# Index scores from un-normalised x, with three weight chunks in the first stage

**Profiler page.** The page is one execution under the profiler, slowest core; times in us unless marked ns, Lnnn a source line. Parts: engine busy times, 40 slices in busy tenths (PEclk is TensorE's granted clock), DMA queues, the critical chain, the costliest instruction groups (busy, mean ns, idle before and its releaser), DMA issues.

```text
span 363.6 us, 6263 instructions; the slowest of 8 cores (361.2 to 363.6 us)
## 1 busy us (share of the span) xinstructions
PE 350.6 (96%) x2481; PEld 326.0 (90%) x2481; DVE 284.6 (78%) x523; ACT 155.9 (43%) x236; POOL 100.1 (28%) x88
## 2 busy tenths in 40 slices
PE   6899999999999989999999999999999999999993
PEld 6688977878999979999988999999999999999983
DVE  1679587899999999999987875413867888886974
ACT  3594528723473315500278883034011112225942
POOL 0000000377799652930092000024001322220000
PEclk9699999999999999999999999999999999999999
DMA  6995520328899972233329533799999999659911
GB/s 136 298 343 177 158 86 0 116 72 277 250 318 342 306 262 96 79 116 117 109 63 297 227 117 108 206 346 328 327 302 311 360 340 341 219 173 293 327 74 60
DMA packets 23681, 77.07 MB, mean 212 GB/s; under 512 B 2786, under 2 KB 4578, under 8 KB 23524
## 3 DMA queue, kind: packets, MB, share of 16 engines
q1 hardware_dynamic: 22032, 73.11, 61.9%
q10 hardware_dynamic: 1620, 3.56, 3.6%
HBM read 73.76 MB, written 0.53 MB: 204 GB/s over the span
## 4 chain that ended last, share of the span: by engine, by line
PE 68%; DVE 21%; ACT 3%; DMA 2%; issue 2%; POOL 2%; SPq 0%; DVEq 0%; ACTq 0%; POOLq 0%
PE pair L539 35%; PE pair L529 9%; PE pair L530 8%; PE pair L531 8%; DVE score L1505 5%; DVE top L1504 4%; DVE rank_out L1525 2%; DMA w_raw<-wts_dram 2%; DVE tie_out L1529 2%; DVE rank_out L1527 2%; PE pair L804 2%; POOL v_st L1352 2%; PE pair L751 1%; PE pair L791 1%; PE pair L643 1%
## 5 line engine op out<-in xcount | busy, mean ns | idle before, releaser
L539 PE MATMUL pair<-hg,w_raw 128*128 128x130 f32 x704 | 79.1, 274 | 0.0
L539 PEld LDWEIGHTS pair<-hg,w_raw 128*128 128x128 f32 x704 | 78.9, 190 | 0.0
L539 PE MATMUL pair<-xo,w_raw 128*128 128x130 f32 (+1 forms) x576 | 66.6, 276 | 0.2 <-ACT v_st L1123 0.2
L539 PEld LDWEIGHTS pair<-xo,w_raw 128*128 128x128 f32 x576 | 65.7, 191 | 0.7 <-ACT v_st L1123 0.4
L438 POOL TENSOR_TENSOR w_lo<-w_raw,w_hi 128x1024 fp32r<-128x1024 f32 x11 | 26.0, 2368 | 63.9 <-ACT w_hi L917 63.9
L1504 DVE MAX8 top<-score 128x8 f32<-128x1024 f32 x32 | 39.2, 1226 | 1.0
L1505 DVE MATCH_REPLACE8 score<-top,score 128x1024 f32<-128x1024 f32 x32 | 38.7, 1208 | 0.0
L529 PE MATMUL pair<-xg,w_hi 128*128 128x512 f32 x80 | 33.2, 416 | 3.2 <-DVE xg L1426 2.9
L530 PE MATMUL pair<-xg,w_hi 128*128 128x512 f32 x80 | 32.3, 404 | 0.0
L531 PE MATMUL pair<-xg,w_lo 128*128 128x512 f32 x80 | 32.2, 402 | 0.0
L917 ACT CAST w_hi<-w_raw 128x1024 fp32r<-128x1024 f32 x29 | 29.6, 1049 | 2.4 <-DMA w_raw<-wts_dram 2.3
(11 more groups left out here) (247 smaller groups left out, 631.6 us busy)
## 6 DMA issues: line engine op xcount, KB each, us to landing
w_raw<-wts_dram SPq DMA_DIRECT2D x125, 512.0 KB, 8.4
x_in<-xT_dram SPq DMA_DIRECT2D x5, 512.0 KB, 11.7
k_st<-k_lo ACTq DMA_DIRECT2D x8, 256.0 KB, 6.3
x_in<-xT_dram SPq DMA_DIRECT2D x6, 256.0 KB, 9.2
w_raw<-wts_dram SPq DMA_DIRECT2D x4, 256.0 KB, 8.9
s_bc<-hs_dram ACTq DMA_DIRECT2D x1, 1024.0 KB, 10.1
x_res<-xT_dram SPq DMA_DIRECT2D x8, 65.0 KB, 3.0
cbias<-cbias_dram SPq DMA_DIRECT2D x1, 512.0 KB, 18.3
```

The costliest lines, as they stand in the source:

```text
L539: last = T.matmul(out, w_raw[s][:, first_block + k], x[:, k, cols], start=k == 0, stop=k == blocks - 1)
```

**Starting point.**

| | before |
|---|---|
| time, median of 2 runs | 365.66 us (365.15 to 366.16) |
| the profiled execution | 365.52 us, span 363.6 us |
| TensorE matmul busy | 350.6 us (96%) |
| VectorE busy | 284.6 us (78%) |
| ScalarE busy | 155.9 us (43%) |
| GpSimd busy | 100.1 us (28%) |
| DMA | 77.07 MB, mean 212 GB/s |

**Computes.**

```python
xn = rms_norm(h, norm_mix_g)                 # (1, 1024, 1024)
q, k, v, iq, ik, iw, ch, cb, cc, gates = split(xn @ w_in)
# 8 heads of 64 for q, k, v and iq; ik is one head of 64; iw has 8 columns
score = einsum('bqhs,bqh->bqs', relu(einsum('bqhd,bsd->bqhs', iq, ik)), iw * 8**-0.5 * 64**-0.5)
top_val, top_idx = top_k(where(causal, score, -inf), 256)
attn = softmax_attention(q, k[top_idx], v[top_idx])
conv = causal_dwconv(cc * ch, conv_w)
g_a, g_c = split(sigmoid(gates + b_gate))
h = h + (g_a * (attn @ w_attn_out) + g_c * ((cb * conv) @ w_conv_out)) @ w_o
gt, val = split(causal_dwconv(rms_norm(h, norm_ffn_g) @ w_up, ffn_conv_w))
return rms_norm(h + (silu(gt) * val) @ w_down, norm_final_g)
```

**Modification.** The index key, the index queries and the index weights are used un-normalised: the head sum is multiplied once by the inverse rms of the key's token, `score` on VectorE and `hs` on GpSimd; the query's own factor is left out, as it does not alter the order of a row's scores. `iq` is split into `iq_hi` and `iq_lo`, the key is held twice (partitions 0 to 63 and 64 to 127), and two heads are multiplied in turn, each by three matmuls of 64 rows. The first stage has a third chunk, the second key chunk, for its first four blocks; the four others follow one after each pair of heads. The first pieces of the three chunks are one block (64 KB). The warm-up has 4 plain and 22 wide matmuls. The additions to `hs` move from VectorE to ScalarE and GpSimd, with a bias of their own.

```diff
-EARLY_HALVES = [(C_IK, 0), (C_KEY[0], 0), (C_IK, 1), (C_KEY[0], 1)]
-HALF_BLOCKS = [slice(0, 4), slice(4, 8)]
+EARLY = [C_IK, C_KEY[0], C_KEY[1]]
+PIECES = [slice(0, 1), slice(1, 4), slice(4, 8)]
+EARLY_PIECES = [(c, n) for n in range(3) for c in EARLY]
...
-    o = ["ik", ("k", 0), ("w", C_IQ), "ssq", ("w", C_IQ + 1), ("w", C_IQ + 2), "iq", "v7", "n0_bc", "iw"]
-    o += [("dots", 0), ("dots", 1), "iwt"] + [("dots", h) for h in range(2, NH)] + ["hdots", ("k", 1)]
+    o = ["ik", ("k", 0), ("w", C_IQ), ("w", C_IQ + 1), "ssq", ("w", C_IQ + 2), "v7", "iw", "iq", "iwt", "n0_bc"]
+    o += [("dots", h) for h in range(NH)] + ["hdots", ("k", 1)]
...
-        WARM_UP = 10
+        WARM_UP, WARM_WIDE = 4, 22
+        EARLY_STEPS = 4
...
-            load_half(C_IK, 0)
-            load_x(0)
-            load_half(C_KEY[0], 0)
-            load_x(1)
-            load_x(2)
-            load_half(C_IK, 1)
-            load_half(C_KEY[0], 1)
-            for d in range(3, DT):
+            load_piece(C_IK, 0)
+            load_piece(C_KEY[0], 0)
+            load_x(0, 1)
+            load_piece(C_KEY[1], 0)
+            load_x(1)
+            for c in EARLY:
+                load_piece(c, 1)
+            load_x(2)
+            load_x(3)
+            for c in EARLY[0:2]:
+                load_piece(c, 2)
+            for d in range(4, DT):
                 load_x(d)
+            load_piece(C_KEY[1], 2)
...
             for n in range(WARM_UP):
-                T.matmul(psum("ssq")[:, 0:P], ones[:], ones[:], start=True, stop=True)
-            for n in range(4):
-                T.matmul(psum("ssq")[:, 0:P], warm[:, 0:P], warm[:, 0:P], start=True, stop=True)
+                T.matmul(psum("iq")[:, 0:P], ones[:], ones[:], start=True, stop=True)
+            for n in range(WARM_WIDE):
+                T.matmul(psum("iq")[:, 0:2 * NQ], warm[:, 0:P], warm[:], start=True, stop=True)
...
             for k in range(DT):
-                if k % 4 == 0:
-                    wait_early_low(pe, C_IK, k // 4)
-                first_products("ik", C_IK, k, sum(len(input_steps(d)) for d in range(k)) + 1)
-                if k % 4 == 0:
-                    wait_early_low(pe, C_KEY[0], k // 4)
-                first_products(("k", 0), C_KEY[0], k)
+                gained = sum(len(input_steps(d)) for d in range(k)) + 1
+                for n in range(2):
+                    if n < len(input_steps(k)):
+                        pe.wait_ge(gained_lo, gained + n)
+                    early_products("ik", C_IK, k, n)
+                    early_products(("k", 0), C_KEY[0], k, n)
+                if k < EARLY_STEPS:
+                    for n in range(2):
+                        early_products(("k", 1), C_KEY[1], k, n)
...
                 for cols in HALVES:
-                    T.matmul(psum(name)[:, cols], iq_st[:, p, a, 2:NQ], ik_hi[:, cols], start=True, stop=False)
-                for cols in HALVES:
-                    last = T.matmul(psum(name)[:, cols], iq_st[:, p, a, 2:NQ], ik_lo[:, cols], start=False, stop=True)
-                ends(last, name)
+                    for n, (x, y) in enumerate(((iq_hi, ik_hi), (iq_lo, ik_hi), (iq_hi, ik_lo))):
+                        for a, rows in enumerate(HEAD_ROWS):
+                            last = T.matmul(psum(names[a])[:, cols], x[rows, p, 2:NQ], y[rows, cols], start=n == 0,
+                                            stop=n == 2)
...
-            ends(all_tokens(("k", 1), C_KEY[1], index_work), ("k", 1))
+            weights_to_tokens()
+            inverse_rms()
+            for p in range(HT):
+                index_dots(p)
+                if p == HT - 1:
+                    halo_dots()
+                early_products(("k", 1), C_KEY[1], EARLY_STEPS + p, 0)
+                early_products(("k", 1), C_KEY[1], EARLY_STEPS + p, 1)
...
             act.dma_start(gain[:], gain_dram).then_inc(gain_in, 16)
-            act.dma_start(iw_raw[:].rearrange("p a b -> p (a b)"), iw_dram).then_inc(iw_in, 16)
+            act.dma_start(x_in[:, 0, HALVES[0]], xT[0][:, HALVES[0]]).then_inc(x_loaded[0, 0], 16)
...
+            G.tensor_tensor(hs[0:2], hs[0:2], rrms_bc[0:2], ALU.mult).then_inc(hs_done, 1)
+            G.tensor_tensor(hs[0:2], hs[0:2], hbias[0:2], ALU.add).then_inc(hs_done, 1)
...
+            dve.wait_ge(ik_hi_done, 1)
+            for rows in HEAD_ROWS:
+                V.tensor_tensor(ik_lo[rows], psum("ik")[0:HD], ik_hi[0:HD].bitcast(f32),
+                                ALU.subtract).then_inc(ik_lo_done, 1)
...
-            V.tensor_tensor(ik_f[0:HD], psum("ik")[0:HD], rrms_bc[0:HD], ALU.mult).then_inc(freed("ik"), 1)
...
-            V.tensor_tensor(kf[:, 0], kf[:, 0], rrms_bc[:], ALU.mult).then_inc(keys_scaled, 1)
...
+            wait_evacuated(dve, "n0_bc")
+            step(score_step, V.tensor_tensor(score[:], score[:], rrms_bc[:], ALU.mult))
...
-            topk_rounds(0, 2)
-            wait_output(dve, "hscore")
-            step(hs_step, V.tensor_tensor(hs[0:2], psum("hscore")[0:2], cbias[0:2], ALU.add))
-            V.tensor_tensor(hs[0:2, HALO:HALO + 4], hs[0:2, HALO:HALO + 4], const[0:2, T_HALO:T_HALO + 4],
-                            ALU.add).then_inc(freed("hscore"), 1)
-            topk_rounds(2, 10)
+            topk_rounds(0, 10)
```

More of the change, by code:

```diff
@@ L93 @@
 MASKED = -1e30
-EARLY_HALVES = [(C_IK, 0), (C_KEY[0], 0), (C_IK, 1), (C_KEY[0], 1)]
-WHOLE = [c for c in SPLIT if c not in (C_IK, C_KEY[0])]
-HALF_BLOCKS = [slice(0, 4), slice(4, 8)]
+EARLY = [C_IK, C_KEY[0], C_KEY[1]]
+PIECES = [slice(0, 1), slice(1, 4), slice(4, 8)]
+EARLY_PIECES = [(c, n) for n in range(3) for c in EARLY]
+WHOLE = [c for c in SPLIT if c not in EARLY]
 def lo_engine(c):
-    return "dve" if c in C_KEY[1:3] or c >= C_DN + EARLY_DOWN else "pool"
+    return "dve" if c in C_KEY[2:] or c >= C_DN + EARLY_DOWN else "pool"
 def normalised_by(hh):
@@ L164 @@
 Z = SC + 8 * KB
+GATES = Z + 4 * DT * NT
 def slots():
     halves = [R1 + CHUNK_BYTES * n for n in range(8)]
-    place = {C_IK: halves[0], C_KEY[0]: halves[2], C_KEY[1]: halves[0], C_KEY[2]: halves[2], C_KEY[3]: halves[4]}
+    place = {C_IK: halves[0], C_KEY[0]: halves[2], C_KEY[1]: GATES, C_KEY[2]: halves[0], C_KEY[3]: halves[2]}
     place |= {C_IQ + p: halves[4 + p] for p in range(HT)}
-    place |= {c: halves[(6 + c - C_Q) % 8] for c in range(C_Q, C_V)}
-    place |= {C_V + n: halves[(2 + 2 * n) % 8] for n in range(4)}
-    wide = halves[2:] + halves[:2]
+    place |= {c: halves[(4 + c - C_Q) % 8] for c in range(C_Q, C_V)}
+    place |= {C_V + n: halves[2 * n] for n in range(4)}
+    wide = list(halves)
     wide += [XG + CHUNK_BYTES * n for n in range(2 * EARLY_DOWN, 16)]
@@ L193, in slots, with build @@
         before.append(max(ends, key=order.index) if ends else None)
-        lap.append([place[b] for b in range(c + 1) if b not in (C_IK, C_KEY[0])].count(place[c]))
+        lap.append([place[b] for b in range(c + 1) if b not in EARLY].count(place[c]))
     return place, before, lap
-def build(nc, xT, gain_dram, iw_dram, wts, consts, cbias_dram, gfin_dram, out_dram, hs_dram):
+def build(nc, xT, gain_dram, iw_dram, wts, consts, cbias_dram, hbias_dram, gfin_dram, out_dram, hs_dram):
     f32, f32r, bf16 = mybir.dt.float32, mybir.dt.float32r, mybir.dt.bfloat16
@@ L209, in build @@
     PLACE, held = {}, [0] * 4
-    fixed = {"ik": 0, ("k", 0): 1, "iq": 2, "ssq": 3, "v7": 3, "n0_bc": 3, "iw": 2, "iwt": 2, "hdots": 2, ("k", 1): 1,
-             "hscore": 3, ("k", 2): 0, ("k", 3): 1, "hcol": 2}
-    fixed |= {("dots", h): (0, 3, 2)[h % 3] for h in range(NH)}
+    fixed = {"ik": 0, ("k", 0): 1, "iq": 3, "ssq": 1, "v7": 0, "n0_bc": 1, "iw": 1, "iwt": 1, "hdots": 1, ("k", 1): 2,
+             "hscore": 3, ("k", 2): 0, ("k", 3): 2, "hcol": 1}
+    fixed |= {("dots", h): (0, 3, 1)[h % 3] for h in range(NH)}
     takes = [x for x in ORDER if x[0] != "w"]
[L214 to L217, removed]
     turn = 0
@@ L283, in build @@
     rank_out = [at("rank_out0", [S], bf16, CV + 5 * KB), at("rank_out1", [S], bf16, z[0])]
+    hbias = at("hbias", [S], f32, CV + 12 * KB)
     qb = at("qb", [NH * (P + 1)], f32r, z[0])
+    assert z[0] == GATES
     ga, gc = own("ga", [DT, NQ]), own("gc", [DT, NQ])
     iq_at = z[0]
-    iq_st = own("iq_st", [HT, 2, NQ], f32r)
+    iq_hi, iq_lo = own("iq_hi", [HT, NQ], f32r), own("iq_lo", [HT, NQ], f32r)
     q_st = own("q_st", [HT, 2, NQ], f32r, iq_at)
@@ L347, in build @@
         x_loaded = {(d, n): sem(f"x_loaded{d}_{n}") for d in range(DT) for n in range(2 if d < HALVED_X else 1)}
-        early_loaded = {x: sem(f"early_loaded{x[0]}_{x[1]}") for x in EARLY_HALVES}
+        early_loaded = {x: sem(f"early_loaded{x[0]}_{x[1]}") for x in EARLY_PIECES}
         w_loaded = {a: sem(f"w_loaded{a}") for a in sorted(set(SLOT.values()))}
@@ L409, in wait_low, with wait_early_low @@
             eng.wait_ge(w_lo_done[who], sum(lo_engine(i) == who for i in WHOLE if i <= c))
-        def wait_early_low(eng, c, half):
```

(129 more changed lines are left out.)

106 lines of the change are left out of this document (35 added, 71 removed).

**Effect.** Run time went up by 2.4%.

The changed kernel takes 374.52 us (median) against 365.09 us for the kernel before on the same chips: a ratio of 1.0237, 95% interval 1.0211 to 1.0262. It is slower. The forecast was 360.8 us. Ratios here are formed from undisturbed runs alone, so that a median over all runs can stand above its ratio.

A forecast was written before the change was run, and what follows sets the result against it. The prediction took TensorE to bound the kernel, with VectorE's selection holding it up around 131 us. Sum: 3.5 + 1.8 - 1.0 + 0.6 = 4.9 us less, 365.66 - 4.9 = 360.8 us, range 357.6 to 365.2.

The forecast's parts named there:

- The first stage gains 3.5 us: First stage, 9 to 18 us: warm-up, smaller first pieces and third chunk recover 3.5 us of 3.4 + 1.1 us lost.
- The 64-row products save 1.8 us: Index products: row halves run side by side, so 32 matmul slots become 24, 1.8 us less.
- The new order costs 1 us before the index products: After the queries: iq_lo is needed soon after they end; 1 us charged for that wait, against 0.6 us idle before.
- The products start 3 us earlier, so the ranks come 4 to 5 us earlier: Selection: no wait for the normalised key, less VectorE work; of TensorE's 1.56 us idle at 130 to 160 us, 0.6 us goes.
- In the later stages everything moves earlier together: Later stages: everything moves earlier together; no size of its own in the sum.
- The strongest way to the other side: Index products: 64-row matmuls run one after another, adding 3.7 us; first stage wins only 1.5 us; about 368 us; slower: chance 0.03.

**Why the prediction was wrong.**

The forecast was 4.9 us less; the kernel takes 2.4% more (interval 1.0211 to 1.0262).

The main cause of the outcome is the path of the keys. The change moved the scaling of the first key chunk from VectorE to GpSimd and its splitting on ScalarE from between the relus to behind all of them. Everything that shares these two in-order engines came later. ScalarE, which also issues the DMA moves of the key halves to other partitions, stood behind such moves for 6.6 to 21.5 us, 21.5 us on the last core (not at all before). GpSimd started its share of the ranks at 100 to 110 us and not at 93 to 95 us. TensorE waited 2.7 us for the halo scores on every core and up to 4.1 us for the last key. With the first key alone put back as before, both waits vanish: in the profiled executions the median core ends at 362.7 us, against 366.8 us in the changed kernel and 362.3 us in the kernel before, and the kernel takes 1.4% more than before, not 2.4%.

The core that ended last, and so sets the time, lost most. It did not wait for x and started its selection at 68.3 us, like the last core before; it ended 10.6 us later than that core. On it alone the run of query and convolution weights started 0.3 us ahead of the second key's move, and ScalarE's copy behind the move came 9.7 us after its issue; on the seven other cores the weights came 1.4 to 2.9 us behind the move and the copy 4.3 to 4.5 us after it.

The other 1.4% is a matter of the slowest cores, and its cause is shown only in part. With the first key put back, the last core ended 4.4 us later than the last core before. Of these, 3.7 us were there when its selection started (72.2 and 68.5 us), after a first stage with a late x, and 0.7 us arose behind that. With the products of the third chunk also taken out of the first stage and put behind the index queries, the ratio was 1.0069 (1.0042 to 1.0096). With the halo logits standing 3.6 us later instead, where other work fills TensorE's wait of 2.1 us for the ranks, it was 1.0015 (0.9977 to 1.0054). That hides a wait of which the kernel before has 1.6 us as well, and does not undo a part of the change. So it shows time that can be had there, and neither that this wait caused the 1.4% nor that the change is neutral.

Point by point:

- *The first stage gains 3.5 us.* On the median core it gained 2.9 us: the end moved from 33.5 to 36.2 us with 5.6 us of added products. On the last core it gained nothing (35.1 to 40.8 us). That core waited 3.0 us for x and ran at 1.2 GHz for 6.8 us in the stage, as cores did before. I sized the term on one core; the time is that of the slowest of eight. In the profiled execution this did not set the end, as another core with no late x ended last.
- *The 64-row products save 1.8 us.* The mechanism held: matmuls of the two row halves start in pairs, two per 0.23 us, so that twelve take 1.6 us where eight took 1.86 us. That is about 1 us less over four pairs. The Trainium skill ("TensorE: Matmul & The Clock Gate", section "Part 3: Packing small matmuls — row/col tiling") says that matmuls that use fewer than 128 rows can be placed in different tiles of the array and run at once; the trace agrees, the two of a pair start within 0.04 us of each other. But the gain was not on the path. Two heads now end together, so that two relus and two head sums stand behind the last pair; from the first index product to the selection it takes 16.3 us at the least, 17.1 us on the median core, where it took 15.5 us.
- *The new order costs 1 us before the index products.* It cost 2.1 us on every core, because the copy of the index weights by token (`iw_tok`), which TensorE waits for here, stands behind `iq_lo` on VectorE, and on five of eight cores a stretch at half clock came behind it. This term was mis-sized by half, and the clock was left out.
- *The products start 3 us earlier, so the ranks come 4 to 5 us earlier.* Failed. The reason given was that nothing waits for the normalised key any more, but TensorE had waited only 0.6 us for it. The index products started 0.8 us earlier on the median core and 2.5 us later on the last; the selection started 1.1 us later and 4.2 us later. The ranks came 2.0 us earlier on the median core and 3.2 us later on the last. TensorE's 1.6 us wait for them went on every core, which is more than the 0.6 us that I counted, but the wait for the last key, 0 to 4.1 us, stood in its place. Only the step inside it held: from the start of the selection to the ranks it is 59.6 us on six of the eight cores and not 62.7 us, 3.1 us less, as the removed additions say. On the slowest core it is 66.2 us, since GpSimd's share of the ranks came late.
- *In the later stages everything moves earlier together.* This is the step that turned the sign. I followed what the change took off VectorE and did not follow where it put it: the scaling and splitting of the first key had no term in my sum, and nor had the halo scores' operations (`hs`) on GpSimd. The hs operations cost 2.4 us each on GpSimd, behind a scaling of 2.4 us and a low half of 2.4 us, where VectorE had done the additions in 1.22 and 1.93 us. From the start of the selection to the transposes of the halo probabilities the last core took 89 us, where the last core before took 79 us.
- *The strongest way to the other side* (64-row matmuls one after another, 368 us) was the wrong rival; that did not happen.

The clock made most waits dearer. I had charged a wait on TensorE at its length. The 2.7 us wait for the halo scores was followed on all eight cores by 3.4 or 6.8 us at 1.2 GHz, which costs 1.7 or 3.4 us more. So a gain of the first stage may turn into a loss: a TensorE that comes early to a result that is fixed by another engine waits longer, and then pays for it. No run separates this from the rest. On the last core it went the other way: it had only 3.4 us at 1.2 GHz there, and its weights came early enough to meet the second key's move. A core whose second key's move started at almost the same time (93.4 and 93.5 us) but which had 6.8 us at 1.2 GHz started its weights 1.6 us later and ended 6.5 us earlier. That is one pair of cores in one execution.

That the two waits cannot be taken away one by one was shown as well. With the wait for the halo scores alone removed, by later transposes, the kernel took 3.6% more than before; with the hs operations back on VectorE, 3.4% more. In both, the next weight loads started 2.4 to 3.3 us ahead of the second key's move on every core, and ScalarE's copy behind it came 9.1 to 11.6 us after its issue.

Open: why x comes late on one to four of the eight cores of a run, and on other cores in other runs, was not tried. What the kernel with the first key put back would give with the third chunk behind the queries and the halo logits later at once was not run either. Nor was one with the index part as before, so what the un-normalised scores and the 64-row products add to the 3.7 us of the last core is open.

**What to carry to other kernels.**

When work is moved off a busy engine, follow it to the queue that takes it and list what stands behind it there, DMA waits included; "this engine has slack" is an average. Before crediting TensorE with time saved early, find the next result it must wait for and ask who makes it; if that one is not earlier, the gain becomes a wait, and possibly a slow clock. When a wait is taken away from one engine, look which transfers start sooner by it and what they will meet: here weight loads met the moves of the keys, and the kernel became slower. With several cores, read each step on the core that is last, not on the one that is typical: here the first stage gained 2.9 us on the median core and nothing on the core that ended it last.

**What the runs showed of the hardware that I had not expected.**

- Waits of TensorE and the granted clock. After the 1.6 us wait for the ranks in the kernel before, none of eight cores fell to 1.2 GHz. After a wait of 2.1 us near 48 us, 22 of 48 did (six kernels; five of eight in the changed one). After the 2.7 us wait for hs, eight of eight did. Behind the 2.1 us the stretch lasted 3.4 us each time, behind the 2.7 us it lasted 3.4 or 6.8 us. So the same wait cost a core 0 or 1.7 us more at the one place and 1.7 or 3.4 us at the other, and the cores concerned differ from kernel to kernel.
- A 256 KB move between partitions, issued by ScalarE, two such together, let the copy behind them start 4.3 us after the issue of the first when DMA was at 0.38 to 0.56 of its time, and 10.6 us after it when DMA was at 0.99 to 1.01 of its time. Over seven kernels of eight cores each, the copy came 4.2 to 5.7 us after the issue on the 39 cores where the run of weight loads started behind the move, and 9.1 to 11.6 us after it on the 17 where the loads started 0.3 to 3.3 us ahead of it.
- GpSimd took 2.39 us to multiply 2 x 1024 elements of `hs` and 2.41 us for 128 x 1024 elements of the keys: the number of partitions made no difference.
